# Experts of a mixture layer computed as 24 tiles of two 64-row parts, with side B's weights loaded through GpSimd's queue, and the sample softmax in chunks

## The edit

A tile is now two parts of 64 rows, which may belong to two experts: there are 48 parts, and tile j holds part j (side A, columns 0 to 63) and part j+24 (side B, columns 64 to 127). Each side has two weight slots. SyncE loads side A, GpSimd's queue loads side B between the gathers of the rows, and VectorE copies side B's slot into a fixed place (4096 columns for gate and up, 2048 for down) that the matmuls read. A load of tile j waits for the use of tile j-2. The matmuls of a tile are issued once for each side, on 64 columns of PSUM partitions each. The loops are unrolled six times in place of four, and the gathered rows have three buffers in place of four. In the sample softmax the maximum is gathered while the scores are copied out, and the exponential runs in five parts that the turns of the probabilities follow one by one.

```diff
+def score_parts(v):
+    return [v.ps[:, 1024 * k:1024 * (k + 1)] for k in range(4)] + [v.ps[:, PAST:PAST + NT]]
...
+        pe.wait_ge(s["act_se"], 5 * half + c // 2 + 1)
...
-        ch.mark(act.activation(v.ps, v.ps, ACT.Exp, bias=v.smx[:, 1:2], scale=SCALE, accum_out=v.srs[:, 0:1]), s["act_se"], half + 1)
+        if half:
+            act.wait_ge(s["dve_steps"], step("dve_osb", 0))
+        for k, part in enumerate(score_parts(v)):
+            ch.mark(act.activation(part, part, ACT.Exp, bias=v.smx[:, 1:2], scale=SCALE, accum_out=v.part_sum[:, k:k + 1]), s["act_se"], 5 * half + k + 1)
...
-            ch.mark(dve.tensor_copy(v.ps[:, 512 * c:512 * c + n], ps[:, (4 + c % 2) if c < NCH else 6, 0:n]), s["dve_ss"], k + 1)
-        ch(dve.tensor_reduce(v.smx[:, 0:1], v.ps, AX, ALU.max))
+            ch.mark(dve.tensor_scalar(v.ps[:, 512 * c:512 * c + n], ps[:, (4 + c % 2) if c < NCH else 6, 0:n], 1.0, None, ALU.mult, ALU.max,
+                                      accum_out=v.part_mx[:, c:c + 1]), s["dve_ss"], k + 1)
+        ch(dve.tensor_reduce(v.smx[:, 0:1], v.part_mx, AX, ALU.max))
         ch.mark(dve.tensor_scalar(v.smx[:, 1:2], v.smx[:, 0:1], -SCALE, None, ALU.mult), s["dve_sm"], half + 1)
-        dve.wait_ge(s["act_se"], half + 1)
+        dve.wait_ge(s["act_se"], 5 * (half + 1))
+        ch(dve.tensor_reduce(v.srs[:, 0:1], v.part_sum, AX, ALU.add))
...
-NTILE = (2 * TOK + NE * (P - 1)) // P
-W_SLOTS = 4
-WEXP, STAGED, YR = 0, 18432, 24576
+HP = P // 2
+PARTS = (2 * TOK + NE * (HP - 1)) // HP
+NTILE = PARTS // 2
+UNROLL = 6
+W_SLOTS = 2
+WEXP, WB_FIXED, WB_SLOTS, STAGED = 0, 12288, 18432, 18432
...
-    def gate_up(j, k):
-        slot = pe.value_load(m.meta[0:1, bass.ds(j, 1)], min_val=0, max_val=(W_SLOTS - 1) * W_SLOT)
-        pe.wait_ge(s["act_xe"], j + (1 + base))
-        pe.wait_ge(s[f"w_in{k}"], (j + (4 - k)) * 12 + 48 * (NTILE // 4) * l)
+    def gate_up(i, k):
+        slot = pe.value_load(m.meta[0:1, bass.ds(i * UNROLL + k, 1)], min_val=0, max_val=(W_SLOTS - 1) * W_SLOT)
+        pe.wait_ge(s["act_xe"], nth(i, k, 1) + base)
+        pe.wait_ge(s[f"ga_in{k % 2}"], nth(i, k, 2, 32) + 32 * (NTILE // 2) * l)
+        pe.wait_ge(s["dve_cg"], nth(i, k, 1) + base)
         for d in range(DT):
-            last = pe.matmul(ps[:, 2 + k % 2, :], v.xt[:, k % 2, d], v.w[:, bass.ds(slot + d * 512, 512)], start=(d == 0), stop=(d == DT - 1))
+            pe.matmul(ps[0:HP, 2 + k % 2, :], v.xt[:, k % 2, d, 0:HP], v.wa[:, bass.ds(slot + d * 512, 512)], start=(d == 0), stop=(d == DT - 1))
+            last = pe.matmul(ps[HP:P, 2 + k % 2, :], v.xt[:, k % 2, d, HP:P], v.wf[:, d * 512:d * 512 + 512], start=(d == 0), stop=(d == DT - 1))
         last.then_inc(s["pe_gu"], 1)
-    def down(j, k):
-        slot = pe.value_load(m.meta[0:1, bass.ds(j, 1)], min_val=0, max_val=(W_SLOTS - 1) * W_SLOT)
-        pe.wait_ge(s["dve_ht"], j + (1 + base))
-        if not (isinstance(j, int) and j == 0):
-            pe.wait_ge(s["act_ye"], j + base)
+    def down(i, k):
+        slot = pe.value_load(m.meta[0:1, bass.ds(i * UNROLL + k, 1)], min_val=0, max_val=(W_SLOTS - 1) * W_SLOT)
+        pe.wait_ge(s["dve_ht"], nth(i, k, 1) + base)
+        if not first(i, k):
+            pe.wait_ge(s["act_ye"], nth(i, k - 1, 1) + base)
+        pe.wait_ge(s[f"da_in{k % 2}"], nth(i, k, 2, 16) + 16 * (NTILE // 2) * l)
+        pe.wait_ge(s["dve_cd"], nth(i, k, 1) + base)
         for c in range(2):
             for f in range(2):
-                last = pe.matmul(ps[:, 5 + c, :], v.hidt[:, k % 2, f], v.w[:, bass.ds(slot + (4096 + f * D + c * 512), 512)], start=(f == 0), stop=(f == 1))
+                at = 4096 + f * D + c * 512
+                pe.matmul(ps[0:HP, 5 + c, :], v.hidt[:, k % 2, f, 0:HP], v.wa[:, bass.ds(slot + at, 512)], start=(f == 0), stop=(f == 1))
+                last = pe.matmul(ps[HP:P, 5 + c, :], v.hidt[:, k % 2, f, HP:P], v.wf[:, at:at + 512], start=(f == 0), stop=(f == 1))
         last.then_inc(s["pe_dn"], 1)
...
+    def side_b(i, k):
+        return dve.value_load(m.meta[0:1, bass.ds(i * UNROLL + k + NTILE, 1)], min_val=0, max_val=(W_SLOTS - 1) * W_SLOT)
+    def copy_gate_up(i, k):
+        slot = side_b(i, k)
+        settle()
+        dve.wait_ge(s[f"gb_in{k % 2}"], nth(i, k, 2, 32) + 32 * (NTILE // 2) * l)
+        if not first(i, k, 1):
+            dve.wait_ge(s["pe_gu"], nth(i, k - 1, 1) + base)
+        mark(dve.tensor_copy(v.wf[:, 0:4096], v.wb[:, bass.ds(slot, 4096)]), s["dve_cg"], nth(i, k, 1) + base)
+    def copy_down(i, k):
+        slot = side_b(i, k)
+        settle()
+        dve.wait_ge(s[f"db_in{k % 2}"], nth(i, k, 2, 16) + 16 * (NTILE // 2) * l)
+        if not first(i, k, 1):
+            dve.wait_ge(s["pe_dn"], nth(i, k - 1, 1) + base)
+        mark(dve.tensor_copy(v.wf[:, 4096:6144], v.wb[:, bass.ds(slot + 4096, 2048)]), s["dve_cd"], nth(i, k, 1) + base)
...
+    with dve.Fori(1, NTILE // UNROLL) as i:
+        for k in range(UNROLL):
+            copy_gate_up(i, k)
+            up(i, k - 1)
+            copy_hid(i, k - 1)
+            copy_down(i, k - 1)
...
+def load_gate_up(eng, a, l, w, slot, e, new, sem):
+    dst = w[:, bass.ds(slot, 4096)].rearrange("p (k n) -> p k n", n=512)
+    for d, name in ((dst[:, :, 0:FF], "w_gate"), (dst[:, :, FF:], "w_up")):
+        eng.dma_start(d, a[name][l, bass.ds(e, 1)].rearrange("o (k p) n -> p (o k) n", p=P), cond=new).then_inc(sem, 16)
+def load_down(eng, a, l, w, slot, e, new, sem):
+    eng.dma_start(w[:, bass.ds(slot + 4096, 2048)].rearrange("p (k n) -> p k n", k=2),
+                  a["w_down"][l, bass.ds(e, 1)].rearrange("o (k p) n -> p (o k) n", p=P), cond=new).then_inc(sem, 16)
...
+    def weights(i, k):
+        slot, e, new = of(i, k, 0, (W_SLOTS - 1) * W_SLOT), of(i, k, 1, NE - 1), of(i, k, 2, 1)
+        early = isinstance(i, int) and UNROLL * i + k < W_SLOTS
+        if not early:
+            sp.wait_ge(s["pe_gu"], nth(i, k - W_SLOTS, 1) + base)
+        load_gate_up(sp, a, l, v.wa, slot, e, new, s[f"ga_in{k % 2}"])
+        if not early:
+            sp.wait_ge(s["pe_dn"], nth(i, k - W_SLOTS, 1) + base)
+        load_down(sp, a, l, v.wa, slot, e, new, s[f"da_in{k % 2}"])
...
-            pool.wait_ge(s["pe_xg"], NTILE * l + j - 3)
-        pool.indirect_dma_start(v.x[:, j % 4], None, a["h_rows"], bass.IndirectOffsetOnAxis(ap=m.tok_of[:, j:j + 1], axis=0)).then_inc(s[f"x_in{j % 4}"], 16)
+        if j >= 3:
+            pool.wait_ge(s["pe_xg"], NTILE * l + j - 2)
+        pool.indirect_dma_start(v.x[:, j % 3], None, a["h_rows"], bass.IndirectOffsetOnAxis(ap=m.tok_of[:, j:j + 1], axis=0)).then_inc(s[f"x_in{j % 3}"], 16)
+        slot, e, new = (pool.value_load(m.meta[0:1, PARTS * row + NTILE + j:PARTS * row + NTILE + j + 1], min_val=0, max_val=top)
+                        for row, top in enumerate(((W_SLOTS - 1) * W_SLOT, NE - 1, 1)))
+        if j >= W_SLOTS:
+            pool.wait_ge(s["dve_cg"], NTILE * l + j + 1 - W_SLOTS)
+        load_gate_up(pool, a, l, v.wb, slot, e, new, s[f"gb_in{j % 2}"])
+        if j >= W_SLOTS:
+            pool.wait_ge(s["dve_cd"], NTILE * l + j + 1 - W_SLOTS)
+        load_down(pool, a, l, v.wb, slot, e, new, s[f"db_in{j % 2}"])
```

More of the change, by code:

```diff
@@ L1721, in tensor_attend @@
         last.then_inc(s["pe_ss"], 1)
-        pe.wait_ge(s["act_se"], half + 1)
         turn_probs(half, 0)
@@ L1924, in moe_views @@
     v = Views()
-    v.w = m.at(WEXP, W_SLOTS * W_SLOT)
+    v.wa, v.wb, v.wf = m.at(WEXP, W_SLOTS * W_SLOT), m.at(WB_SLOTS, W_SLOTS * W_SLOT), m.at(WB_FIXED, W_SLOT)
     flat = m.hT.rearrange("p d t -> p (d t)")
[L1927 to L1931, removed]
+    v.x = flat[:, 0:3072].rearrange("p (b d) -> p b d", b=3)
+    v.xt = flat[:, 3072:5120].rearrange("p (b d r) -> p b d r", b=2, d=DT)
+    v.hid = flat[:, 5120:5632].rearrange("p (b f) -> p b f", b=2)
+    v.hidt = flat[:, 5632:6144].rearrange("p (b f r) -> p b f r", b=2, f=2)
+    v.y = flat[:, 6144:8192].rearrange("p (b d) -> p b d", b=2)
     v.wr, v.rb, v.lg = m.at(WR, DT, NLOG), m.at(RB, NLOG), m.at(LG, TT, NLOG)
@@ L1935, in moe_views @@
     v.w16 = [w[:, 8 + 4 * k:12 + 4 * k].rearrange("p k e -> p (k e)").rearrange("p (t g e) -> p t g e", t=TT, g=4) for k in range(2)]
-    v.w1 = [w[:, 16 + k, 0:TT] for k in range(8)]
+    v.w1 = [w[:, 16 + k, 0:TT] for k in range(6)] + [m.small[:, 330 + TT * k:330 + TT * (k + 1)] for k in range(2)]
     mk = m.at(MK, 8, TT * NE)
@@ L1943, in moe_views @@
     v.pm = m.rstd[:, 0:2 * PMS * P].rearrange("p (b n c) -> p b n c", b=2, n=PMS)
-    v.lgt, v.runs = m.at(PM, TOK), m.at(PM + NTILE * NE, TT + 1, NE)
+    v.lgt, v.runs = m.at(PM, TOK), m.at(PM + PARTS * NE, TT + 1, NE)
     v.jm = m.at(JM, 2 * TT, NTILE)
-    v.cmp = m.at(PM, NTILE, NE)
+    v.cmp = m.at(PM, PARTS, NE)
     v.stage = m.at(STAGED, TT, D)
@@ L1956, in result_at, with nth @@
     return ps[:, b:b + 4, :].rearrange("p b (h r) -> p (b h) r", h=2)
+def nth(i, k, per, unit=1):
+    return i * (UNROLL // per * unit) + unit * (k // per + 1)
 def pe_moe(pe, m, s, l):
```

(174 more changed lines are left out.)

14 lines of the change are left out of this document (9 added, 5 removed).

## The program it belongs to

```python
def hier_moe(h, w_coarse, b_coarse, w_fine, b_fine, w_gate, w_up, w_down):
    ...
    gates = jnp.sum(jax.nn.one_hot(eid, N_EXPERTS, dtype=jnp.float32) * fw[..., None], axis=1)
    hid = jax.nn.silu(jnp.einsum('nd,edf->nef', hf, w_gate)) * jnp.einsum('nd,edf->nef', hf, w_up)
    hid = hid * gates.astype(hid.dtype)[..., None]
    return jnp.einsum('nef,efd->nd', hid, w_down).reshape(b, t, d)

def sparse_attend(q, k_sel, v_sel, valid):
    ...
    s = jnp.where(valid[:, :, None, None, :], s, -jnp.inf)
    pr = jax.nn.softmax(s, axis=-1)
    o = jnp.einsum('btkgn,btnkd->btkgd', pr, v_sel.astype(jnp.float32))
```

## The kernel as it stood

| | before |
|---|---|
| time, median of 3 runs | 2430.07 us (2429.91 to 2435.28) |
| profiled execution, its own time | 2430.85 us |
| its span | 2429.0 us |
| mean granted TensorE clock | 0.858 |
| TensorE busy (PE) | 1857.7 us, 76% |
| VectorE busy (DVE) | 919.7 us, 38% |
| ScalarE busy (ACT) | 665.0 us, 27% |
| GpSimd busy (POOL) | 208.4 us, 9% |
| DMA moved | 315.66 MB, mean 130 GB/s |

### Profiler output for the unedited kernel

How to read it: one execution, slowest core, us unless ns; L and a number is a source line. 1 busy time by engine, 2 the same in 40 slices (tenths; PEclk the granted TensorE clock), 3 DMA queues, 4 the chain that set the end, 5 groups by cost and what they waited for, 6 DMA issues and landing times.

```text
span 2429.0 us, 25525 instructions
## 1 busy us (share of the span) xinstructions
PE 1857.7 (76%) x8405; PEld 1030.9 (42%) x8406; DVE 919.7 (38%) x2215; ACT 665.0 (27%) x1008; POOL 208.4 (9%) x237
## 2 busy tenths in 40 slices
PE   3499995558765508977798699999933669999994
PEld 2355553444321104654465444444422334444443
DVE  2401226873658897742212500000047830000005
ACT  1301221004546605622201322222232222222212
POOL 0000000002210000024200000000030000000002
PEclk9699996678976658988899799999956779999996
DMA  5300001002267610056500498752150056688316
GB/s 222 131 0 2 5 6 30 8 11 52 67 211 275 246 35 1 1 176 246 174 0 2 162 326 315 289 199 95 52 186 4 2 213 215 224 301 295 147 52 223
DMA packets 150651, 315.66 MB, mean 130 GB/s; under 512 B 29709, under 2 KB 96777, under 8 KB 144409
## 3 DMA queue, kind: packets, MB, share of 16 engines
q1 hardware_dynamic: 114257, 186.04, 22.3%
q0 software_dynamic: 27088, 94.87, 11.3%
q10 hardware_dynamic: 9216, 33.56, 3.4%
HBM read 365.69 MB, written 48.58 MB: 171 GB/s over the span
## 4 chain that ended last, share of the span: by engine, by line
PE 46%; DVE 12%; DMA 4%; ACT 2%; issue 2%; POOL 1%; DVEq 0%; ACTq 0%; SPq 0%; POOLq 0%
PE ps L2020 18%; PE ps L2030 9%; PE ps L1752 5%; PE ps L2006 2%; DMA arena<-y_rows,slots 1%; PE ps L1633 1%; PE ps L1966 1%; PE ps L1691 1%; PE ps L1643 1%; PE ps L1665 1%; DVE arena L2448 1%; DMA arena<-in_cache_k_dram,rows_past 1%; DVE arena L2125 1%; DVE hT L564 1%; DVE arena L1420 1%
## 5 line engine op out<-in xcount | busy, mean ns | idle before, releaser
L2020 PE MATMUL ps<-arena,hT 128*128 x1024 | 455.4, 598 | 3.4 <-ACT hT L2077 3.4
L2020 PEld LDWEIGHTS ps<-arena,hT 128*128 128x128 f32 x1024 | 191.5, 192 | 221.9 <-issue 221.9
L2030 PE MATMUL ps<-arena,hT 128*128 x512 | 230.5, 593 | 2.3 <-ACT arena L2090 2.3
L2223 DVE TENSOR_TENSOR hT<-hT,ps 128x256 f32<-128x256 f32 x64 | 27.0, 421 | 466.9 <-ACT hT L2084 466.9
L437 PE MATMUL ps<-arena,hT 128*128 128x512 f32 (+5 forms) x576 | 172.9, 462 | 1.2 <-ACT arena L522 1.2
L2306 POOL DMA_INDIRECT hT<-h_rows,tok_of x64 | 60.2, 941 | 886.6 <-PE ps L2006 572.8
L2030 PEld LDWEIGHTS ps<-arena,hT 128*128 128x128 f32 x512 | 92.4, 190 | 95.5 <-issue 95.5
L2084 ACT ACTIVATE hT<-ps 128x256 f32<-128x256 f32 x64 | 24.6, 385 | 374.6 <-PE ps L2020 374.6
L437 PEld LDWEIGHTS ps<-arena,hT 128*128 128x128 f32 (+1 forms) x576 | 93.6, 183 | 75.4 <-issue 70.4
L1752 PE MATMUL ps<-hT,arena 128*128 128x352 f32 x384 | 116.4, 467 | 3.1 <-DMA arena<-in_w_out_dram 3.1
L2229 DVE COPY hT<-ps 128x256 f32<-128x256 f32 x64 | 27.2, 425 | 233.0 <-PE ps L2012 233.0
(11 more groups left out here) (455 smaller groups left out, 2598.6 us busy)
## 6 DMA issues: line engine op xcount, KB each, us to landing
arena<-in_w_gate_dram SPq DMA_DIRECT2D x64, 1024.0 KB
arena<-in_w_up_dram SPq DMA_DIRECT2D x64, 1024.0 KB
arena<-in_w_down_dram SPq DMA_DIRECT2D x64, 1024.0 KB
arena<-in_w_ada_dram SPq DMA_DIRECT2D x40, 1024.0 KB, 5.1
y_rows<-arena ACTq DMA_DIRECT2D x64, 512.0 KB, 3.7
arena<-in_w_ada_dram SPq DMA_DIRECT2D x4, 2048.0 KB, 23.3
h_rows<-arena SPq DMA_DIRECT2D x16, 512.0 KB, 3.4
...
```

The lines of the kernel that those rows point to most:

```text
L2020: last = pe.matmul(ps[:, 2 + k % 2, :], v.xt[:, k % 2, d], v.w[:, bass.ds(slot + d * 512, 512)], start=(d == 0), stop=(d == DT - 1))
L2030: last = pe.matmul(ps[:, 5 + c, :], v.hidt[:, k % 2, f], v.w[:, bass.ds(slot + (4096 + f * D + c * 512), 512)], start=(f == 0), stop=(f == 1))
```

## Measured

New time over old: 0.9639, so faster.

| | before | after |
|---|---|---|
| time, median | 2431.03 us (4 runs, 2429.91 to 2435.28) | 2344.12 us (4 runs, 2340.70 to 2347.99) |
| ratio | 1 | 0.9639, 95% interval 0.9628 to 0.9651 |
| span of the profiled execution | 2429.0 us | 2343.6 us |
| mean granted TensorE clock | 0.858 | 0.834 |
| expert loop of layer 0, first turn to last down | 373.4 us | 327.8 us |

The account below looks back on a forecast made before the run. The prediction took TensorE, busy without a gap, to bound both expert loops. It summed 2430 - 182 - 13 + 10 + 20 + 30 + 5 = 2300 us, range 2255 to 2370.

Parts of the forecast that it names:

- the 182 us that 16 tiles are worth: Both expert loops: 32 tiles become 24 per layer at 11.4 us a tile, 182 us saved.
- A tile's price: Expert loops: a tile with twice the passes, each on 64 columns, takes 11.4 us again.
- VectorE's copies: Expert loops: copying side B's weights between gate/up blocks is hidden or about 1 us a tile; 10 us put.
- The bound of 4.4 us for 4096 columns: Expert loops: side B's copy takes at most 4.4 us, judged by the 4100-element maximum, against 4.36 us of other TensorE work.
- Late loads: Expert loops: full DMA engines and loads looking two tiles ahead, not four, cause stalls of 15 us a layer, 30 in all.
- The first tile of a layer: Start of each expert loop: waits for side B's 3 MB behind the routing, 10 us each, 20 in all.
- Sample softmax: Sample attention: the maximum nearly vanishes and the exponential shrinks, about 13 us saved.
- only the first quarter of the exponential stays: Sample softmax: of the 3.71 us exponential TensorE waits for, twice, only the first quarter remains; part of the 13 us.
- Longer routing tables: Routing: longer tables cost 5 us.
- The way to the other side: Expert loops: 64-column passes run one after another, a tile takes 22 us, kernel near 2750 us; chance of slower 0.08.

Follow-up runs that it names:

- 7.5 us alone: The kernel before with only the sample softmax in chunks (maximum gathered in the copies, exponential in five parts): 2424.40 us against 2431.86 us.

## Review

### Why the prediction was right in direction and 44 us too low

The forecast was 2300 us with a range of 2255 to 2370; the median was 2344.12. The main cause of the measured outcome is what the forecast named: eight tiles of 11.4 us fewer in each of the two expert loops, because two 64-column groups of TensorE run side by side: a pair of passes takes the 0.43 us of one. With the passes of one side issued first and then those of the other, the kernel took 2626.79 us in place of 2344.12, slower than before the change. Of the 182 us that 16 tiles are worth, the two loops kept 84.3: 27 us went to the higher price of a tile, 53 to late loads, and 18 to the start and the end of the loops. The forecast had 0 and 10 us (for copies) on the first, 30 on the second and 20 on the third.

**A tile's price, forecast as 11.4 us again: 12.0 us.** This was mis-sized. The pairs of passes do run in the time of one, but each change between 64-column and 128-column work costs about 0.15 us, four times a tile, and the forecast had no term for it. In a kernel that loads no expert weights after the first, full-width passes in place of the pairs took 20 us off (2291.05 to 2271.11 us), and the stride fell from 12.0 to 11.39 us with all copies in place; by the strides, 0.6 us in 46 of them is 27 us. The Trainium skill says on its page "TensorEngine Tiling (Array Packing)", section "Key Properties", that changing the tiling mode drains TensorE; the trace agrees in that each change costs time, 0.15 us.

**VectorE's copies, forecast at 10 us: nothing in the undisturbed tile.** The bound of 4.4 us for 4096 columns held, the copy took 2.30 us, and it was hidden behind 4.4 us of other TensorE work. The Trainium skill states on its page "VectorE: DVE Perf Modes", section "What auto-detection actually checks", that an operation with a single source takes a double rate where source and destination are both in SBUF, with a condition on the shape. The trace agrees: a copy of 2048 columns within SBUF took 1.23 us, as long as one of 1024 columns out of PSUM.

**Late loads, forecast as 15 us a layer: 23 and 30 us, 53 us by the times.** With the tile's price this is one of two misses of more than 20 us. The forecast laid them to full DMA engines and a look-ahead of two tiles. The look-ahead was shorter than that. A load waits in a queue that works in order. The gate/up load of tile j needs only the gate/up of j-2 done, but in front of it stands the down load of j-1, which waits for the down passes of j-3, and TensorE runs those one block of turns and down (4.6 us) after the gate/up of j-2. With register loads and issue the load went out some 10 us before it was needed, 6 us later than it could have, at a time when the engines were at 341 to 370 GB/s. Issuing the gate/up load ahead of that down load gave 2298.33 us, and on side A alone 2302.70 us; leaving the loads out gave 2291.05. So it was mostly the order in SyncE's queue; what the reorder left is 7 us by the medians and 4 by the strides. Behind each of the six longest waits of this kind, of 4.2 to 7.4 us, the granted clock was lower too: after one of 4.4 us it was 0.81, and the gate/up block took 8.8 in place of 7.1 us.

**The first tile of a layer, forecast at 10 us each: 7 us, and 2 more at the loop's end.** Between the first turn of rows and the first gate/up pass lie 10.2 us in layer 0, against 3.2 before, because the copy waits for side B's up weights until 1398.86 us. GpSimd had issued these loads at 1389.72 and 1390.68, behind the first gather of rows, where SyncE had issued side A's at 1378.12; an earlier issue wasn't tried. The end of the loop is 2 us longer too, as the last copy for down stands ahead of the last down passes: they waited 2.9 us in place of 1.1. With both, the loop of a kernel with the later loads left out and full-width passes stays 12 us above 24 tiles of the old loop: 7.2 us before the first gate/up pass, 1.3 up to the second tile's, and 3.5 at the end, 1.7 of these because the passes behind that wait ran partly at the lower clock.

**Sample softmax, forecast at 13 us: 7.5 us alone.** The maximum left the path as forecast. The step that failed is "only the first quarter of the exponential stays": ScalarE has to run all five parts before it copies the first turned probabilities, and the five parts take 5.5 us where one took 3.8. Only the first turn of probabilities, 1.2 us a half, was hidden by the split. In the changed kernel the stage is 4.7 us shorter, in other profiled kernels with the same softmax 2.6 to 8.8; it has waits for gathered cache rows, which vary.

**Longer routing tables, forecast at 5 us: none seen.** From the routing's first matmul to the first turn of rows it is 30.9 us in layer 0, against 31.4.

**The way to the other side**, passes that run one after another, was the right one to name: it is what happens when neighbours in the stream use the same columns, and it took 2626.79 us where 2750 had been put, since the last four passes of one side still ran beside the first four of the other in each block.
